# Layer 0's queries, keys and values projected token group by token group

## What was changed

For layer 0 the plan takes four slabs at once (two of queries, one of keys, one of values) and walks the token groups outside and the slabs inside. A key tile in the odd cores' program no longer spans 512 columns; its first 128 columns are a fourth group of their own. The load order becomes: X's first group with the first slab, then three slabs, then the rest of X. The step `aux` stays behind the loop, so it now follows keys and values. Layer 1 keeps its order.

```diff
--- before.py
+++ after.py
@@ -44,7 +44,7 @@
     if half:
         g0 = [(128, 512), (512, 896), (896, nt)]
         g1 = [(256, 512)] + g0[1:]
-        return Geo(h, nm, h + nm, nt, 128, 0, [g0, g1], g0 + [(0, 128)], [[(0, 512)] + g0[1:], [(128, 512)] + g0[1:]])
+        return Geo(h, nm, h + nm, nt, 128, 0, [g0, g1], g0 + [(0, 128)], [g0 + [(0, 128)], g0])
     g = [(256, 640), (640, 1024), (1024, nt)]
     return Geo(h, nm, h + nm, nt, 256, 248, [g, g], g, [g, g])
 
@@ -487,9 +487,43 @@
     def layer(l):
         R0 = GRP[l][0][0]
         G = GRP[l]
-        nfirst = 2 if l == 0 else 4
-        qs = [get(("in", l, i)) for i in range(nfirst)]
-        for gi in range(3):
+        def k_tile(sl, c, gi):
+            lo, hi = KG[l][gi]
+            key = ("k", l, c, gi)
+            buf = scr_next() if hi == NT else None
+            tile("k", key, sl, c, lo, hi, (K.aev, key), l=l, t=c, gi=gi, buf=buf, bfree=buf_free.get(buf))
+            if buf is not None:
+                buf_free[buf] = (K.okp[c], l)
+            tick()
+
+        def v_tile(sl, b):
+            lo, hi = b * 128, min(b * 128 + 128, NT)
+            key = ("v", l, b)
+            r0 = max(NP - 128 - lo, 0)
+            out = hi > NP - 128
+            buf = scr_next() if out else None
+            tile("v", key, sl, 0, lo, hi, (K.aev, key), l=l, b=b, buf=buf, bfree=buf_free.get(buf), arg=(r0, lo + r0 - NP + 128))
+            if out:
+                buf_free[buf] = (K.ovp[b - LB + 1], l)
+            tick()
+        if l == 0:
+            qkv = [get(("in", 0, i)) for i in (0, 1, 4, 5)]
+            for gi, (lo, hi) in enumerate(KG[0]):
+                for i in range(2):
+                    if gi < 3:
+                        q_tiles(0, qkv[i], (2 * i, 2 * i + 1), gi)
+                        if gi == 2:
+                            release()
+                for c in range(2):
+                    k_tile(qkv[2], c, gi)
+                if gi == len(KG[0]) - 1:
+                    release()
+                for b in range(lo // 128, (hi - 1) // 128 + 1):
+                    v_tile(qkv[3], b)
+            release()
+        nfirst = 4
+        qs = [get(("in", l, i)) for i in range(nfirst)] if l else []
+        for gi in range(3) if l else ():
             if gi == 1:
                 while len(side) > 1:
                     side_step()
@@ -501,29 +535,18 @@
                 if gi == 2:
                     release()
         step("aux", l=l)
-        sl = get(("in", l, 4))
-        for c in range(2):
-            for gi, (lo, hi) in enumerate(KG[l]):
-                key = ("k", l, c, gi)
-                buf = scr_next() if hi == NT else None
-                tile("k", key, sl, c, lo, hi, (K.aev, key), l=l, t=c, gi=gi, buf=buf, bfree=buf_free.get(buf))
-                if buf is not None:
-                    buf_free[buf] = (K.okp[c], l)
-                tick()
-        release()
+        if l == 1:
+            sl = get(("in", l, 4))
+            for c in range(2):
+                for gi in range(3):
+                    k_tile(sl, c, gi)
+            release()
         step("kc", l=l)
-        sl = get(("in", l, 5))
-        for b in range(KG[l][0][0] // 128, LB + 1):
-            lo, hi = b * 128, min(b * 128 + 128, NT)
-            key = ("v", l, b)
-            r0 = max(NP - 128 - lo, 0)
-            out = hi > NP - 128
-            buf = scr_next() if out else None
-            tile("v", key, sl, 0, lo, hi, (K.aev, key), l=l, b=b, buf=buf, bfree=buf_free.get(buf), arg=(r0, lo + r0 - NP + 128))
-            if out:
-                buf_free[buf] = (K.ovp[b - LB + 1], l)
-            tick()
-        release()
+        if l == 1:
+            sl = get(("in", l, 5))
+            for b in range(KG[l][0][0] // 128, LB + 1):
+                v_tile(sl, b)
+            release()
         ctr["ring"] = 3
         step("vrow", l=l)
         side.append(attention(l))
@@ -647,12 +670,11 @@
         step("x", t=c)
         if c == 0:
             load_slab()
-    load_slab()
+    for _ in range(3):
+        load_slab()
     for p in range(4, 8):
         step("x", t=p)
-    load_slab()
     step("xlast")
-    load_slab()
     step("consts")
     layer(0)
     layer(1)
@@ -802,7 +824,7 @@
             nk = 128 + nq
             msk = not half and q0 == 256
             gq = next(gi for gi, (lo, hi) in enumerate(core.geo.GRP[l]) if lo <= q0 < hi)
-            w.wait_ge(K.aev, ("k", l, gp, 2))
+            w.wait_ge(K.aev, ("k", l, gp, len(core.geo.KG[l]) - 1))
             if half == 0:
                 w.wait_ge(K.vev, ("pad", l))
             for jj in range(2):
```

## What the kernel has to compute

```python
def _layer(x, pos0, kv_prev, ...):
    z = x @ w_in                                                     # (B, L, IN_W)
    ...
    q, k, v, gb, gc, h, pin = jnp.split(z, idx, -1)
    ...
    if kv_prev is None:
        a = _swa_prompt(q, k, v, bias_by_dist, sinks)
        nk, nv = k[:, -WINDOW:], v[:, -WINDOW:]
    else:
        a, nk, nv = _swa_decode(q, k, v, kv_prev[0], kv_prev[1], bias_by_dist, sinks)
    ...
    mix = jnp.concatenate([a, c, pm], -1) @ w_o
    x = _ln(DEEPNORM_ALPHA * x + mix, ln1_g, ln1_b)
```

## The kernel as it stood

| | |
|---|---|
| time, median of 3 runs | 2814.67 us |
| profiled execution: time, span of the slowest core | 2814.66 us, 2813.1 us (core 0; cores 2806.9 to 2813.1) |
| TensorE matmul busy | 2719.1 us, 97% |
| TensorE weight load, VectorE, ScalarE, GpSimd busy | 62%, 52%, 33%, 18% |
| chain that ended last | TensorE 90%, VectorE 2%, issue 2%, ScalarE 2%, DMA 2%, GpSimd 1% |
| slab<-w_in transfers | x56, 512.0 KB each, median 11.1 us from issue to landing |
| first matmul to run | at 11.34 us (core 0), 21.04 us (core 1) |

### One profiled run, no edit

How to read it: one execution, slowest core, us unless ns; L and a number is a source line. 1 busy time by engine, 2 the same in 40 slices (tenths; PEclk the granted TensorE clock), 3 DMA queues, 4 the chain that set the end, 5 groups by cost and what they waited for, 6 DMA issues and landing times.

```text
span 2813.1 us, 51507 instructions; the slowest of 8 cores (2806.9 to 2813.1 us)
## 1 busy us (share of the span) xinstructions
PE 2719.1 (97%) x18484; PEld 1737.0 (62%) x18484; DVE 1454.5 (52%) x3254; ACT 925.9 (33%) x2005; POOL 515.2 (18%) x779
## 2 busy tenths in 40 slices
PE   6999999999999999999998989999999999999994
PEld 4655666666666666666665556666666666666663
DVE  0375467563555355435615744765535544563456
ACT  1565056330232033113635730643203311330236
POOL 2221063000000000001723101710000000001025
PEclk9999999999999999999999999999999999999997
DMA  9513824434443533344473255334444334434425
GB/s 159 110 31 68 201 45 80 79 77 86 76 76 58 94 70 65 67 87 76 84 199 51 46 144 109 61 76 75 81 89 76 61 68 84 76 66 73 89 47 126
DMA packets 84337, 238.02 MB, mean 85 GB/s; under 512 B 9288, under 2 KB 30032, under 8 KB 83536
## 3 DMA queue, kind: packets, MB, share of 16 engines
q0 software_dynamic: 61136, 190.23, 38.9%
q1 hardware_dynamic: 22944, 44.41, 5.4%
HBM read 405.99 MB, written 21.27 MB: 152 GB/s over the span
## 4 chain that ended last, share of the span: by engine, by line
PE 90%; DVE 2%; issue 2%; ACT 2%; DMA 2%; POOL 1%; DVEq 0%; POOLq 0%; ACTq 0%; SPq 0%
PE ps L740 56%; PE ps L797 22%; PE ps L776 4%; PE ps L785 4%; PE ps L755 1%; DMA X<-xg 1%; PE ps L909 1%; PE ps L834 1%; PE ps L815 1%; PE ps L859 1%; DMA slab<-w_in 0%; DMA vpo<-scr 0%; PE ps L865 0%; DVE xT L1313 0%; ACT xT L1033 0%
## 5 line engine op out<-in xcount | busy, mean ns | idle before, releaser
L740 PE MATMUL ps<-X,slab 128*128 128x386 bf16 (+3 forms) x10944 | 1680.5, 315 | 27.6 <-DMA slab<-w_in 12.6
L740 PEld LDWEIGHTS ps<-X,slab 128*128 128x128 bf16 x10944 | 1058.9, 97 | 631.8 <-issue 55.8
L797 PE MATMUL ps<-H,slab 128*128 128x384 bf16 (+1 forms) x4224 | 647.5, 313 | 0.0
L976 ACT ACTIVATE scr<-ps,fcw_s 128x384 f32<-128x384 f32 (+1 forms) x528 | 291.7, 554 | 1060.7 <-PE ps L740 1058.2
L797 PEld LDWEIGHTS ps<-H,slab 128*128 128x128 bf16 x4224 | 411.1, 97 | 223.6 <-issue 1.1
L1248 DVE SCALAR_TENSOR_TENSOR scr<-ps,fcw_s,scr 128x384 f32<-128x384 f32 (+1 forms) x528 | 308.3, 584 | 357.8 <-ACT scr L976 351.2
L1251 DVE SCALAR_TENSOR_TENSOR scr<-ps,fcw_s,scr 128x384 f32<-128x384 f32 (+1 forms) x528 | 309.0, 585 | 58.4 <-DVE scr L1248 4.6
L1384 POOL DMA_DIRECT2D slab<-w_up x88 | 47.2, 536 | 910.0 <-PE ps L740 678.3
L1258 DVE TENSOR_TENSOR H<-scr 128x384 bf16<-128x384 f32 (+1 forms) x264 | 141.8, 537 | 93.2 <-ACT scr L994 63.5
L1004 ACT ACTIVATE scr<-xT 128x384 bf16<-128x384 f32 (+1 forms) x192 | 94.0, 495 | 209.2 <-DVE xT L1207 82.4
L1430 POOL TENSOR_TENSOR H<-H,xT 128x384 f32<-128x384 f32 (+1 forms) x168 | 146.9, 874 | 40.5 <-DVE xT L1226 11.9
(11 more groups left out here) (183 smaller groups left out, 1573.7 us busy)
## 6 DMA issues: line engine op xcount, KB each, us to landing
slab<-w_up POOLq DMA_DIRECT2D x176, 512.0 KB, 7.0
slab<-w_dn POOLq DMA_DIRECT2D x96, 384.0 KB, 5.8
slab<-w_in POOLq DMA_DIRECT2D x56, 512.0 KB, 11.1
slab<-w_o POOLq DMA_DIRECT2D x32, 512.0 KB, 7.7
xT<-xr SPq DMA_DIRECT2D x16, 531.0 KB, 14.1
xT<-spill SPq DMA_DIRECT2D x16, 531.0 KB, 11.0
slab<-w_dl POOLq DMA_DIRECT2D x16, 512.0 KB, 7.5
spill<-xT SPq DMA_DIRECT2D x2, 3072.0 KB, 19.9
```

Source lines behind the costliest of these rows:

```text
L740: mm = e.matmul(PSB[s.bank][:, 0:n], lhsT=core.weights(s.slab, k, s.mcol * 128, 128), rhs=core.X(k, s.lo, s.hi), start=(k == 0), stop=(k = ...
L797: mm = e.matmul(PSB[s.bank][:, 0:n], lhsT=core.weights(s.slab, i, s.mcol * 128, 128), rhs=core.H(c, s.lo, s.hi), start=(i == 0), stop=(i = ...
L976: e.activation(out=M.scr[s.buf][:, 0:m], in_=PSB[s.bank][:, 0:m], func=AF.Copy, scale=core.fcw(l, PR0[s.b] + s.j + s.t * NPAIR, 0)).then_i ...
```

## Expected

TensorE was taken as the bound, first by loads and then by itself. The sum was 2814.7 + 3 (later start) + 5 (stall at the scores), about 2823 us, range 2810 to 2833.

## On the chip

Change in run time: +0.86%.

The change made the kernel slower: 2840.43 us (median) against 2814.67 us, ratio 1.0086 with a 95% interval of 1.0073 to 1.0099. By that ratio the loss is about 24 us, three times the 8 us that were forecast. Some executions of every kernel here, the one before among them, are longer because one die ran at a lower clock; the ratios and the comparisons leave them out.

What follows compares the result with a forecast made beforehand.

Steps and rivals of the forecast that it cites:

- Where the block starts: Layer 0 projections: unbroken TensorE run begins near 51.6 us instead of 38.3, partly filled by added matmuls; net loss about 3 us.
- Where the stall is: Second score step, about 6 us after the values: TensorE stops because late ckT holds VectorE's copy; about 5 us.
- "about 5 us" for the stall: Second score step: ckT, behind four slabs taking 21.7 us, lands some 10 us after the values; new stall about 5 us.
- The way to the other side: Before 38.31 us: four-slab work hides the loads, ckT comes in time, some 6 us of idle gained; 2809 us.

## Review

### Why the prediction had the direction and not the size

**The main cause.** The kernel became 24 us slower (ratio 1.0086) because the step that issues the attention's bias tables and cached keys stayed behind the block of queries, keys and values, at whose end four slabs are released and loaded anew. TensorE stood still at the second score step for 16.0 to 19.6 us, mean 17.2, and ran most of the next 7 us at the lower clock, 2.5 us more on core 0; the values ended 1.3 us later in the mean. The time is that of the slowest core, so these need not add up to 24. With that step moved ahead of the block, and all else as changed, the kernel took 2814.25 us, ratio to before 1.0009 (0.9998 to 1.0020).

**Where the block starts: right.** The forecast said that two more slabs (four transfers) ahead of X's second group delay the unbroken run of TensorE by 13.3 us, of which the first group's keys and values fill 10.4: a net loss of about 3 us. On core 0 the run began 12.8 us later (51.09 against 38.31 us), and the values ended 0.7 us later, 1.3 us in the mean of the cores. That core 0 came out below 12.8 - 10.4 = 2.4 us is luck with the clock, which the sum did not have: before, its run began at the lower clock and lost 1.7 us by it (216 matmuls in 33.36 us, against 31.68 us on core 4), and after it began at full clock. On core 4 it went the other way: the run began 13.7 us later, its first 88 matmuls took 17.29 us instead of the 14.46 of core 0, and the values ended 13.7 - 10.4 + 2.8 = 6.1 us later. The new order won nothing, since the added work in the shadow of the load is paid for by added load ahead of it.

**Where the stall is: right in place and mechanism.** A late `ckT` (the cached keys, issued by GpSimd) holding VectorE's copy, and through it the second score step, was named. The sum gave it 5 us.

**The term that failed: "about 5 us" for the stall, which measured 17.2 us in the mean.** Two things were wrong in it.

- `ckT` by itself was priced too low. With SyncE's tables issued early and only the caches late the stall was 10.8 us in the mean and the time 2830.74 us, against 2812.42 us for the kernel before. `ckT` was to land 10 us after the values, from four slabs, 4.2 MB, at 193 GB/s; it landed 17 us after them on core 0 (106.56 us; the values ended at 89.45). The stretches from the first slab to that landing ran at 151 and 179 GB/s, the first with a DMA share of 0.83, and they moved 14.0 x 151 + 17.0 x 179, that is 5.2 MB: stores, the caches and the pooling weights went beside the slabs. TensorE reached the score step 7 us after the values, about as forecast, and VectorE's copy and four scores add 1.9 us, so the stall is 17 + 1.9 - 7 = 11.9 us, as measured there. The profile before had a warning: the same transfer, with the DMA engines full, took 24.8 us from its issue at 58.84 us to the end of VectorE's wait at 83.63.
- The forecast followed GpSimd's list alone. SyncE issues its part of the same step in order too, and there it now follows the stores of keys and values, so `gtab`, 1 MB of bias tables that the scores read, was issued at 89.04 us instead of 46.93. That made the other 6.4 us of the mean, in two ways. On the even cores `gtab` was the last to land, 1.7 to 3.2 us behind the copy. On the odd cores it was in time, but `ckT` beside it landed 18.2 to 20.7 us after its issue, where it took 10.3 to 12.3 us with the tables early. With the caches early and the tables late the stall was some 12 us on the even cores and 1.6 us or less on the odd ones, and the time 2829.1 us.

A third term was missing: behind the stall TensorE came back at the lower clock. Core 0 showed a granted clock of 0.59 over the next 7.1 us, which cost 2.5 us.

**The way to the other side**, slabs hiding the loads wholly and 6 us of idle won, did not come about even with the tables and caches in time: 2814.25 us, where 2809 was named for it.

The Trainium skill, page "DMA: Bandwidth & Descriptors", section "Issuing engines are not separate DMA queues", says that transfers started by different engines run on the same 16 DMA engines and interleave there. The traces agree: `ckT`, issued by GpSimd, landed 18.4 us after its issue on core 1 when SyncE's tables ran beside it, and 10.4 us when they had gone ahead; on core 0 it was 17.1 and 15.5 us.

What stays open: why the unbroken run began at the lower clock on some cores and at full clock on others, and why it began only 8.2 us later on core 5, where the values ended 3.9 us earlier; no run took either apart. On core 1 the first output projection starts 23.2 us later (342.4 against 319.2 us); later values (0.7 us), the stall (17.3 us) and the lower clock behind it (2.3 us) make 20.3 of them, and what the other 2.9 us are was not found.

### What to carry to other kernels

When a block of steps is made longer or moved as one, look in each engine's list, one by one, for the issues that stood between its old parts: whatever stays behind it waits for all that the engine does in the block, the stores and buffer releases included. A stretch in which the DMA engines have nothing to do, followed by one in which the compute engine waits for a transfer, was here the sign that an issue stood too late in some list. Price a late transfer by all that is queued with it at the time, from every engine, and look whether the profile before already has the same transfer in a crowd. Add the time at the lower clock behind the stall; here it was 2.5 us behind 16.7.

### What the runs showed of the hardware

The same transfer of 1 MB, `gtab`, ended VectorE's wait 7.6 us after its issue on an odd core (102.41 to 110.06 us) and 17.2 us after it on an even core (92.05 to 109.28 us) in one and the same run, that with the tables late and the caches early. On the even core four slabs had been issued in the 14 us before it, on the odd core two in the 15 us before it. A transfer of 256 KB, `ckT`, landed 18.4 us after its issue on core 1 of the changed kernel and 10.4 us after it where SyncE's tables had been issued ahead of the block. TensorE's granted clock was 0.59 over 7.1 us and 0.58 over 6.9 us behind stalls of 16.7 and 17.9 us (cores 0 and 4 of the changed kernel), and 0.50 over 6.2 us behind one of 11.2 us (core 4, tables early); on core 0 it was 1.00 in the stretch before the stall, 75.0 to 88.2 us.
